# Hybrid decoder layer: the root step and the gate's tanh move behind the second of every two exponentials on ScalarE

## What was changed

On ScalarE the logarithm stays in front of the first exponential of a pair. The root step moves from behind that first exponential to behind the second one (`g` odd). The gate's tanh, which stood behind the first exponential of the pair after its filling, moves one step earlier, behind the second exponential of the pair of its filling. The tanh of the first gate of a head is the exception: the table `GATE` puts it behind the root step of the last "ss", one step later than before. On VectorE `qk_write` moves one step later, and `gate_write` stays where it was except for the first gate, which moves with its tanh.

```diff
+GATE = {i: job[1] for i, job in SLOT.items() if job[0] == "vg" and job[3] == 16 and job[1]}
+GATE[max(i for i, job in SLOT.items() if job[0] == "ss") + 1] = 0
...
                 h, i = divmod(g - 1, NST)
-                squared = 0 <= h < 7 and SLOT.get(i, ("",))[0] == "ss"
-                if squared:
+                if 0 <= h < 7 and SLOT.get(i, ("",))[0] == "ss":
                     ln(h + 1, SLOT[i][1])
...
                     e.activation(out=pt[g % NPT][:, :, c0:512], in_=ps[:, b:b + 2, c0:512], func=AF.Exp).then_inc(sem["a_exp"], 1)
-                if squared:
-                    rsq(h + 1, SLOT[i][1])
-                h, i = divmod(g - 2, NST)
-                if 0 <= h < 7 and SLOT.get(i, ("",))[0] == "vg" and SLOT[i][3] == 16:
-                    tanh_g(h + 1, SLOT[i][1])
+
+                if g % 2 == 1:
+                    h, i = divmod(g - 2, NST)
+                    if 0 <= h < 7 and SLOT.get(i, ("",))[0] == "ss":
+                        rsq(h + 1, SLOT[i][1])
+                    h, i = divmod(g - 1, NST)
+                    if 0 <= h < 7 and i in GATE:
+                        tanh_g(h + 1, GATE[i])
...
-                h, i = divmod(g - 3, NST)
+                h, i = divmod(g - 4, NST)
                 job = SLOT.get(i, ("",)) if 0 <= h < 7 else ("",)
                 if job[0] == "ss":
                     qk_write(h + 1, job[1])
                 h, i = divmod(g - 4, NST)
-                job = SLOT.get(i, ("",)) if 0 <= h < 7 else ("",)
-                if job[0] == "vg" and job[3] == 16:
-                    gate_write(h + 1, job[1])
+                if 0 <= h < 7 and i in GATE:
+                    gate_write(h + 1, GATE[i])
```

## The program it belongs to

```python
h = rms_norm(x, norm_gain)
z = h @ w_in                       # (4096, 6144)
# group A: gated linear recurrence over 1024 channels (not touched here)
y_lru = rg_lru(causal_depthwise_conv(z[:, 0:1024])) * silu(z[:, 1024:2048])
# group B: differential attention, 8 heads
q = rms_norm(zq, q_norm_gain)      # zq, zk: (4096, 8, 2, 64)
k = rms_norm(zk, k_norm_gain)
for head, block in ...:            # causal, with a T5 bias
    s1 = q1 @ k1.T / 8 + bias;  s2 = q2 @ k2.T / 8 + bias
    att = (softmax(s1) - lam * softmax(s2)) @ v
att = rms_norm(att, subln_gain) * (1 - lam_init)
y_att = att * silu(g_att)
out = x + concat(y_lru, y_att) @ w_out
```

## The kernel as it stood

| what | value |
|---|---|
| measured time, median of 3 runs | 2372.19 us (2372.02 to 2477.37) |
| profiled execution, own time | 2372.36 us |
| its span (slowest of 8 cores) | 2370.8 us |
| mean granted TensorE clock | 0.970 to 0.973 |
| TensorE busy | 2001.9 us (84%) |
| ScalarE busy | 1567.3 us (66%) |
| VectorE busy | 1353.4 us (57%) |
| L722, exponentials of the scores | 1046.5 us busy, 1152 of them |
| ScalarE idle before L722, mostly for scores | 249.3 us |
| L524, first matmul of the scores: idle before | 152.3 us, of which 131.3 for L722 |
| L687, root step | 128 of them, median 0.631 us |
| L682, logarithm | 128 of them, median 0.597 us |

### Profiler output for the unedited kernel

The page is one execution under the profiler, slowest core; times in us unless marked ns, Lnnn a source line. Parts: engine busy times, 40 slices in busy tenths (PEclk is TensorE's granted clock), DMA queues, the critical chain, the costliest instruction groups (busy, mean ns, idle before and its releaser), DMA issues.

```text
span 2370.8 us, 52310 instructions; the slowest of 8 cores (2361.8 to 2370.8 us)
## 1 busy us (share of the span) xinstructions
PE 2001.9 (84%) x16752; PEld 1148.2 (48%) x16914; DVE 1353.4 (57%) x3298; ACT 1567.3 (66%) x2117; POOL 151.8 (6%) x282
## 2 busy tenths in 40 slices
PE   2688989858889888888988988888898888889999
PEld 1333333326456446545645654554565456554444
DVE  2668878886556565555656556565555665443121
ACT  2777777744777777777777777777777777891000
POOL 1110000000000000100000010001000001000000
PEclk8899989979999999999999999999999999999999
DMA  6461211002000200200020020002000001333775
GB/s 135 174 87 32 43 30 34 23 23 19 4 8 6 24 6 8 24 6 8 6 24 8 6 26 6 6 8 22 8 9 6 6 6 23 64 99 113 233 236 186
DMA packets 102930, 106.57 MB, mean 45 GB/s; under 512 B 53731, under 2 KB 87948, under 8 KB 102668
## 3 DMA queue, kind: packets, MB, share of 16 engines
q1 hardware_dynamic: 45772, 69.13, 9.5%
q0 software_dynamic: 52288, 17.30, 7.2%
q10 hardware_dynamic: 4608, 16.78, 1.7%
HBM read 86.93 MB, written 33.57 MB: 51 GB/s over the span
## 4 chain that ended last, share of the span: by engine, by line
PE 53%; ACT 18%; issue 15%; DVE 9%; DMA 3%; another core or an unknown queue 1%; DVEq 1%; ACTq 1%; POOL 0%; SPq 0%; POOLq 0%
PE ps L559 14%; ACT pt L722 11%; PE ps L524 9%; PE ps L593 9%; PE ps L491 8%; PE ps L473 5%; ACT rq L687 2%; PE ps L418 2%; DVE uu L818 1%; PE ps L439 1%; PE ps L482 1%; DVE uu L810 1%; DMA xa<-x 1%; ACT a L671 1%
## 5 line engine op out<-in xcount | busy, mean ns | idle before, releaser
L722 ACT ACTIVATE pt<-ps 128x1024 bf16<-128x1024 f32 (+3 forms) x1152 | 1046.5, 954 | 249.3 <-PE ps L525 247.3
L559 PE MATMUL ps<-Vh,pt 128*128 128x129 bf16 x8448 | 590.3, 221 | 25.7 <-DVE pt L992 16.0
L559 PEld LDWEIGHTS ps<-Vh,pt 128*128 128x128 bf16 x8448 | 512.1, 98 | 147.0 <-issue 113.9
L524 PE MATMUL ps<-qT,kT 64*128 64x512 bf16 (+3 forms) x1152 | 373.6, 365 | 152.3 <-ACT pt L722 131.3
L525 PE MATMUL ps<-qT,kT 64*128 64x512 bf16 (+3 forms) x1152 | 378.1, 369 | 0.0
L491 PE MATMUL ps<-wvg,xT 128*128 128x256 bf16 x2048 | 304.7, 277 | 12.5 <-DVE gf L889 6.9
L473 PE MATMUL ps<-xT,wqk 128*128 128x512 bf16 x951 | 253.3, 385 | 10.9 <-ACT rq L682 4.3
L524 PEld LDWEIGHTS ps<-qT,kT 64*128 64x128 bf16 x1152 | 86.0, 93 | 342.0 <-issue 330.8
L992 DVE TENSOR_TENSOR pt<-pt,biasT 128x512 bf16<-128x512 bf16 (+1 forms) x312 | 178.6, 584 | 116.8 <-ACT pt L722 115.7
L491 PEld LDWEIGHTS ps<-wvg,xT 128*128 128x128 bf16 x2048 | 173.0, 99 | 106.0 <-issue 89.1
L593 PE MATMUL ps<-wo,mixc 128*128 128x512 bf16 x1003 | 220.1, 379 | 1.3 <-issue 0.3
(11 more groups left out here) (102 smaller groups left out, 2141.1 us busy)
## 6 DMA issues: line engine op xcount, KB each, us to landing
xa<-x SPq DMA_DIRECT2D x16, 1024.0 KB, 5.9
mixc<-mixscr SPq DMA_DIRECT2D x8, 2048.0 KB, 14.2
xres<-x SPq DMA_DIRECT2D x32, 512.0 KB, 7.8
out<-ores ACTq DMA_DIRECT2D x32, 512.0 KB, 5.8
mixscr<-ylb SPq DMA_DIRECT2D x64, 128.0 KB, 1.9
mixscr<-yat SPq DMA_DIRECT2D x64, 128.0 KB, 1.9
wl<-w_in POOLq DMA_DIRECT2D x16, 256.0 KB, 6.5
wqk<-w_in POOLq DMA_DIRECT2D x16, 256.0 KB, 8.2
```

Of the source, the lines that this page charges most:

```text
L524: e.matmul(ps[:, b, c0:512], kT[h % 2][0:64, kb * 128:(kb + 1) * 128], qT[h % 2][0:64, qc * 512 + c0:(qc + 1) * 512], start=True, stop=True)
L559: r = e.matmul(ps[:, 4 + a // 3, o0:o0 + 129], pt[f % NPT][:, comp, j * 128:(j + 1) * 128], Vh[h % 2][:, kb, 0:129], start=(kb == 0 and a ...
L722: e.activation(out=pt[g % NPT][:, :, c0:512], in_=ps[:, b:b + 2, c0:512], func=AF.Exp).then_inc(sem["a_exp"], 1)
```

## Measured

Run time went down by 2.8%.

| | before | after |
|---|---|---|
| median of all runs | 2424.78 us (4 runs, 2372.02 to 2513.55) | 2335.91 us (4 runs, 2303.13 to 2485.59) |
| profiled execution, own time | 2372.36 us | 2308.80 us |
| span by core | 2361.8 to 2370.8 us | 2293.5 to 2307.3 us |
| TensorE busy | 2001.9 us (84%) | 1989.1 us (86%) |
| ScalarE busy | 1567.3 us (66%) | 1576.2 us (68%) |

The ratio of after to before is 0.9717, with a 95% interval of 0.9685 to 0.975: faster by 2.8%, clear of the 2% line. Both medians of all runs contain executions in which the cores of a die ran at a lower clock; the ratio leaves those out, and on the 2372.19 us of before it gives 2372.19 x 0.9717 = 2305.1 us, a gain of 67 us. These are times of the slowest of the eight cores.

The account below looks back on a forecast made before the run. The prediction took TensorE to set the attention stage's pace, with room on ScalarE. It summed 58 + 14 - 8 = 64 us won, giving 2308 us, range 2280 to 2340 us.

Parts of the forecast that it names:

- TensorE sets the pace and ScalarE has room: Attention stage, full-width cycle: TensorE needs about 5.3 us against ScalarE's 4.9 us; ScalarE idles 1.22 us before the following cycle's logarithm.
- The way to the other side: ScalarE sets the pace and delays the next first scores: some 15 us won, about 2357 us; within 2% had chance 0.24.
- 58 us for the root step: Root step moved behind the second exponential: 0.65 us won in each of some 90 full-width places of 112.
- 14 us for the tanh: Gate's tanh, 0.41 us, no longer delaying a second exponential: an estimated 0.2 us won in 70 of 112 places.
- 8 us given back: Losses from accumulator copies before first exponentials, tanh waiting for gate values, and narrow diagonal blocks where VectorE's bias product holds weighted sums.
- the cycle would last 5.3 us: Full-width attention cycle after the change, at TensorE's pace: about 5.3 us, where it lasted about 6 us before.
- 95.1 us in 143 places: Waits of the scores for an exponential, claimed to be those of the whole attention stage before the change.

## Review

### Why the total was right and its terms were not

**The main cause.** The kernel became faster because nothing stands any more between the two exponentials of a pair. TensorE needs the banks that the second exponential empties for its second scores, so whatever ScalarE does ahead of it is waited for; what it does behind it falls into time that ScalarE spends waiting for scores. It is shown by one instruction put into the changed kernel at two places: an unused exponential of 0.63 us at each of the 112 root steps made the kernel 2344.56 us with it between the two exponentials, and 2309.55 us with it behind the second. Same work, 35 us apart. Behind the second, the cycle of two pairs of steps that holds a root step stayed at 5.47 us; between them it went back to the 5.99 us of before. The whole gain is 67 us (ratio 0.9717, 0.9685 to 0.975): 40 us for the tanh, 40 us for the root step on top of it, less some 12 us that a later write on VectorE gives back.

**What bounds the stage: right in the cycle, a little short over the stage.** The prediction took it that TensorE sets the pace and ScalarE has room. With 0.63 us more of work behind the second exponential the cycle stayed at 5.47 us. Over the whole kernel this instruction cost 4 us on the slowest core, within noise, and 10 us in the median of the eight cores (2296.3 to 2306.0 us), so the room isn't free everywhere. The way to the other side that the prediction named, ScalarE becoming the one that sets the pace, did not come about.

**The total: near, through errors that cancel.** Forecast were 64 us less and 2308 us; measured are 67 us less and, on the 2372.19 us of before, 2305.1 us. That closeness is luck: the terms were 58 us for the root step, 14 us for the tanh and 8 us given back, and the runs show 40, 40 and 12 us. The step that failed is the tanh's price, taken at 14 us where 40 us were measured.

**The root step: mechanism right, too large.** 58 us were expected, 0.65 us in each of 90 places. With the root step moved on top of the tanh, and VectorE's write left where it was, the kernel went from 2333.18 to 2293.28 us: 40 us. (Moved without the tanh, and with the later write, it went from 2373.15 to 2336.54 us: 37 us.) Two things were overlooked. The logarithm stays in front of the first exponential and still pushes the second: the second scores come 0.38 us after the first, not 0.22 us, so a full-width cycle wins 5.99 - 5.47 = 0.52 us, and not 0.65 us; that the cycle would last 5.3 us was this error. And fewer places than 90 win that much: 40 us are 0.36 us for each of the 112 root steps.

**The tanh: far too small.** The prediction took 0.2 us in 70 places, 14 us. With the tanh alone moved the kernel took 2333.18 us against 2373.15 us: 40 us, as much as the root step. The price of a single tanh could be read before the change: behind it the second scores followed the first by 0.51 us where 0.22 us is undisturbed, 0.29 us for 0.41 us of tanh. Two gates are 5.40 us apart before and 5.10 us after, even where the tanh waits 1.06 us for its input. In the trace the steps with the gates win 26 us in seven heads, about 0.25 us for each of the 105 tanh that are not a head's first. Another 13 us are won at the turn between the two parts of a head, for which the prediction had no term. There, before the change, the root step, a table load of 1.28 us and the first tanh all stood between two exponentials. The next scores waited 2.65 us at the first turn, and behind that wait the granted clock of TensorE was 0.50 (1.2 GHz) from 685.7 to 690 us. Every core had such a fall at four or five of its seven turns. With the tanh alone moved the longest wait of the scores was 1.0 us, and no core had such a fall in these heads.

**A reading that was wrong.** The prediction calls the waits of the scores for an exponential, 95.1 us in 143 places, those of the whole stage. They are those of 600 to 1820 us; over the whole span there were 131.3 us in 216 places. No term of the sum was built on it.

**What comes back: right in kind and about right in size, by the wrong item.** 8 us were named, for copies of the accumulator, waits of the tanh and narrow diagonals. The item that was measured is VectorE's write of q and k one step later: with that alone put back, the kernel took 2293.28 us, ratio 0.9666 (0.9649 to 0.9683) against 0.9717, about 12 us. In the median of the eight cores it is 8 us; the slowest core has more falls of its granted clock to 0.50 than the others, at 1015 us right behind a wait of 1.50 us for the bias product. The write lands in one step with the copy of the next projection and its square, and, at a diagonal, ahead of the bias product; TensorE's waits for that product between 600 and 1840 us were 31.9 us with the later write and 10.4 us without it. The prediction spoke of the bias product, but not of the write that delays it.

**What the instructions themselves take.** The Trainium skill, page "ScalarE: Activation LUTs", section "What ACT_TABLE_LOAD costs", gives an ACTIVATE with immediate operands 186 ns + 0.833 ns per element whatever its function, by an estimate 0.61 us for 512 elements; the logarithm's 0.60 us and the spare exponential's 0.63 us agree. The root step took 0.63 us before and 0.64 us after; only who waits for it changed. The same section puts a switch of the table set at a load of about 1283 ns and a drain of about 1380 ns. The trace agrees with the load (1.28 us), but shows no drain of that length around it: before the change the root step ends at 683.02 us, the load begins at 683.03 us, and the tanh begins at 684.33 us. Here the measurement decides: the switch costs 1.3 us.

### What to carry to other kernels

Where a consumer hands its buffers back in pairs, ask which of its instructions frees the buffer that is waited for last, and put small work behind that one; price each such piece by the delay of the next producer's start in the trace, not by its own duration. A piece that is two thirds as long can be worth as much: read its own gap, don't scale it down from another's. Look by itself at the one place where several pieces meet, with a table load or a similar long item: a wait of 2.65 us of TensorE had a lower granted clock behind it, which no row of waits counts. When one engine's result is moved, look at what the reader's step now holds, for the moved write can land in front of something that the bottleneck waits for.

### What had not been expected of the hardware

A wait costs more than its row says. Two scores matmuls without a wait start 0.22 us apart though each is recorded with 0.38 us, because the records overlap; with a wait they don't. The row before said 0.50 us, and the second scores were 0.67 us late. After the change they are still 0.16 us late in such a cycle, and no row shows a wait at all.

The rest stands in the busy column: two scores cover 0.60 us undisturbed and 0.77 us once the second come 0.16 us late or more. This is why TensorE's busy time changed with the same instructions. Where all 16914 of its records are kept, its median by core was 2022.2 us before, 2003.2 us with the tanh alone moved and 1999.5 us after. (The 2001.9 and 1989.1 us of the tables belong to two cores that each lack 162 records.) With the unused exponential between the two exponentials it was 2002.4 us, hardly more: the logarithm had pushed those scores apart already, so the whole of that delay shows as waits. The periods at the lower clock, in which the same matmuls take longer, are a part of the difference too.
